# Low-rank norms spread between the value projections, and the norm over heads summed on four column groups with its factors applied in the second attention stage

**Profiler page.** How to read it: one execution, slowest core, us unless ns; L and a number is a source line. 1 busy time by engine, 2 the same in 40 slices (tenths; PEclk the granted TensorE clock), 3 DMA queues, 4 the chain that set the end, 5 groups by cost and what they waited for, 6 DMA issues and landing times.

```text
span 2161.6 us, 41220 instructions
## 1 busy us (share of the span) xinstructions
PE 2035.3 (94%) x18352; PEld 1763.6 (82%) x18352; DVE 1103.9 (51%) x1990; ACT 674.7 (31%) x1214; POOL 152.6 (7%) x145
## 2 busy tenths in 40 slices
PE   5997999999999999989998789999989999999998
PEld 3784444579999999989995378888956999999997
DVE  3225733256555562354545756877754655556323
ACT  3212534133333341232334424333212433324211
POOL 2000000000000000000003623222100000000000
PEclk7998989999999999999998879999999999999999
DMA  9023718222222212321210000000021222222222
GB/s 337 28 79 125 276 40 297 92 79 79 79 79 73 65 52 64 81 91 60 79 49 9 18 2 3 3 3 3 3 83 40 79 79 79 79 79 54 61 74 76
DMA packets 141505, 163.72 MB, mean 76 GB/s; under 512 B 2368, under 2 KB 106864, under 8 KB 141328
## 3 DMA queue, kind: packets, MB, share of 16 engines
q1 hardware_dynamic: 137872, 148.81, 21.1%
q0 software_dynamic: 3456, 12.28, 1.6%
HBM read 157.32 MB, written 3.75 MB: 75 GB/s over the span
## 4 chain that ended last, share of the span: by engine, by line
PE 85%; DVE 9%; DMA 2%; ACT 2%; issue 1%; POOL 0%; ACTq 0%; SPq 0%; DVEq 0%; POOLq 0%
PE ps L220 80%; DMA ring<-in_ada_w 1%; PE ps L1721 1%; DVE small L1244 1%; DVE work L2262 1%; DMA ring<-in_ffn_up 1%; PE ps L1137 1%; DVE work L490 1%; PE ps L341 1%; ACT work L1194 0%; DVE x_lo_r L496 0%; DMA ring<-in_l_w_out 0%; DVE work L2307 0%; PE ps L2039 0%; PE ps L2021 0%
## 5 line engine op out<-in xcount | busy, mean ns | idle before, releaser
L220 PE MATMUL ps<-x_hi_r,w_lo 128*128 128x320 f32 (+3 forms) x2240 | 520.9, 307 | 3.8 <-ACTq L204 2.8
L220 PE MATMUL ps<-x_lo_r,w_hi 128*128 128x320 f32 (+2 forms) x1664 | 391.8, 309 | 8.2 <-DVE g_lo L765 8.2
L220 PE MATMUL ps<-work 64*64 64x64 f32 (+7 forms) x4942 | 361.2, 269 | 38.0 <-ACT work L2182 9.1
L220 PE MATMUL ps<-x_hi_r,w_hi 128*128 128x320 f32 (+2 forms) x1664 | 394.9, 311 | 0.9 <-issue 0.9
L220 PEld LDWEIGHTS ps<-x_hi_r,w_lo 128*128 128x128 f32 (+1 forms) x2240 | 373.1, 187 | 5.9 <-ACTq L204 3.0
L220 PEld LDWEIGHTS ps<-work 64*64 64x64 f32 (+4 forms) x4942 | 234.0, 148 | 148.1 <-issue 90.0
L220 PEld LDWEIGHTS ps<-x_lo_r,w_hi 128*128 128x128 f32 x1664 | 284.5, 189 | 8.8 <-DVE g_lo L765 8.7
L220 PEld LDWEIGHTS ps<-x_hi_r,w_hi 128*128 128x128 f32 x1664 | 281.1, 188 | 1.4 <-issue 1.3
L596 DVE SCALAR_TENSOR_TENSOR work<-ps,par,work 128x511 f32<-128x511 f32 (+1 forms) x188 | 103.3, 549 | 268.2 <-ACT work L730 260.6
L643 DVE TENSOR_TENSOR w_lo<-ring,w_hi 128x1024 fp32r<-128x1024 f32 (+1 forms) x152 | 158.4, 1077 | 96.5 <-ACT w_hi L632 96.5
L730 ACT ACTIVATE work<-ps,par 128x640 f32<-128x640 f32 x88 | 77.9, 886 | 397.9 <-PE ps L220 397.9
(11 more groups left out here) (348 smaller groups left out, 2449.1 us busy)
## 6 DMA issues: line engine op xcount, KB each, us to landing
ring<-in_ada_w SPq DMA_DIRECT2D x24, 2048.0 KB, 7.9
ring<-in_ffn_up SPq DMA_DIRECT2D x44, 1024.0 KB, 7.0
ring<-in_ffn_down SPq DMA_DIRECT2D x16, 1408.0 KB, 6.8
ring<-in_l_w_in SPq DMA_DIRECT2D x11, 1024.0 KB, 5.1
ring<-in_l_w_out SPq DMA_DIRECT2D x4, 2048.0 KB, 9.0
ring<-in_l_w_in SPq DMA_DIRECT2D x3, 2048.0 KB, 9.0
h<-in_xT POOLq DMA_DIRECT2D x1, 2560.0 KB, 14.6
out_yT<-work POOLq DMA_DIRECT2D x2, 768.0 KB, 4.0
```

The source lines that it names most:

```text
L220: return pe.matmul(out, lhsT, rhs, start=first, stop=last)
```

**Timings so far.**

| quantity | value |
|---|---|
| time, median of 3 runs | 2162.46 us (2159.67 to 2165.41) |
| profiled execution: its time, its span | 2163.41 us, 2161.6 us |
| TensorE (PE) busy | 2035.3 us, 94% of the span |
| VectorE (DVE), ScalarE (ACT), GpSimd (POOL) busy | 1103.9, 674.7, 152.6 us |
| chain of work that ended last | PE 85%, DVE 9%, DMA 2%, ACT 2%, issue 1% |
| mean granted TensorE clock | 0.965 of full speed |
| `mix0` from its first value tile to its end | about 140 to 193 us |
| first attention stage | 193 to about 274 us |
| `up0` | about 274 to 321 us |
| second attention stage, to its last value product | 321 to about 390 us; PE busy 65.31 of the 69.00 us from 321 to 390 |

**Task.**

```python
def rmsnorm(x, g, eps=NORM_EPS):
    y = x * lax.rsqrt(jnp.mean(x * x, axis=-1, keepdims=True) + eps)
    return y * g

def even_mixer(hn, p, ctx, layer_idx):
    proj = hn @ p['w_in']
    qa, ka, va, q_down, ckv, kpe = jnp.split(proj, ...)        # 512, 512, 512, 192, 128, 32 columns
    qb = heads(rmsnorm(q_down, p['q_norm']) @ p['w_uq'], HB)   # low-rank norm 1
    ckv = rmsnorm(ckv, p['kv_norm'])                           # low-rank norm 2
    # latent tokens: 2-D rotation of q1, q2, k1, k2, of the 32 rotary columns of qb, and of kpe
    oa = attend(q1, k1a, v_all, sa) - lam * attend(q2, k2a, v_all, sa)
    oa = rmsnorm(oa, p['subln']) * (1.0 - lambda_init)         # norm over each head's 128 columns
    kv = (ckv_all @ p['w_ukv']).reshape(b, Lk, HB, NOPE + VB)
    ob = attend(concat(q_nope, q_pe), concat(k_nope, kpe_h), vb, (NOPE + ROPE_B) ** -0.5)
    return concat(oa, ob) @ p['w_out'], own
```

**Patch.** In `mix0` the first four rotations follow the four low-rank pieces (in banks 6 and 7), the others follow value tiles 0 to 2, and each step of the two norms (sums, root, spread, turn, scale) gets a place of its own between value tiles. The helpers `stats_act`, `stats_pe` and `stats_dve` go away. In `up0` the norm over heads is summed with 32 columns of ones for each head in a column group of its own, so that the sums stand as four rows of 640; root and reciprocal act on these rows. The factors are spread over partitions by a matmul with one column of the identity, broadcast (`sub_factor`), and multiplied in (`sub_scale_dve`) during the first five rounds of the second attention stage. Two query products and three squares move into the end of the first attention stage. The core of the diff:

```diff
...
+        ROT_BANK = (6, 7, 6, 7, 1, 3, 1, 3, 1)
+        def rotated(pe, m):
+            if m >= 2:
+                pe.wait_ge(sg("m0_roped"), m - 1)
+            if m < 8:
+                mm(pe, bank(ROT_BANK[m]), rotA[:, :], q(m, 0, NL) if m < 4 else kk_(m - 4, 0, NL)).then_inc(sg("m0_rot"), 1)
+            else:
+                mm(pe, bank(ROT_BANK[m], 512, 0, QK), rotB[0:QK, 0:QK], kpe_b[0:QK, 0:NL]).then_inc(sg("m0_rot"), 1)
+        def low_sums(pe, k):
+            srcs, mat = low_norms[2][k][0:2]
+            if k >= 1:
+                pe.wait_ge(sg("st_used"), k)
+            else:
+                pe.wait_ge(sg("m0_roped"), 4)
+            for j, (src, kk, *_) in enumerate(srcs):
+                c = 2 * k + j
+                pe.wait_ge(sg("st_sq"), c + 1)
+                token_sums(pe, 3, sqb[0:kk, (c % 2) * NT:(c % 2) * NT + NT], mat[0:kk, :], j == 0, j == len(srcs) - 1)\
+                    .then_inc(sg("st_sum"), 1)
+        def low_turn(pe, k):
+            pe.wait_ge(sg("st_rep"), k + 1)
+            turn_back(pe, 3, k % 2).then_inc(sg("st_turned"), 1)
...
-                for c0, c1 in cuts:
+                for i, (c0, c1) in enumerate(cuts):
                     pe.wait_ge(sg("m0_copied"), n - 2)
                     x_ready = (lambda k: pe.wait_ge(sg("x_lo"), k + 1)) if n == 4 else None
                     project_split(pe, n % 3, lambda k: wh[:, k, c0:c1], lambda k: wl[:, k, c0:c1], xh, xl, KT, x_ready, c1 - c0)\
                         .then_inc(sg("m0_prod"), 1)
                     n += 1
+                    if j == 2:
+                        if i == 0:
+                            pe.wait_ge(sg("m0_loaded"), 16 * 16)
+                        rotated(pe, i)
...
                 if tt == 0:
-                    pe.wait_ge(sg("m0_loaded"), 16 * 16)
                     pe.wait_ge(sg("m0_copied"), V0)
-                if tt == 2:
-                    stats_pe(pe, low_norms)
-                for m in range(2 * tt, min(2 * tt + 2, 9)):
-                    if m >= 2:
-                        pe.wait_ge(sg("m0_roped"), m - 1)
-                    if m < 8:
-                        mm(pe, bank(1 + 2 * (m % 2)), rotA[:, :], q(m, 0, NL) if m < 4 else kk_(m - 4, 0, NL))\
-                            .then_inc(sg("m0_rot"), 1)
-                    else:
-                        mm(pe, bank(1, 512, 0, QK), rotB[0:QK, 0:QK], kpe_b[0:QK, 0:NL]).then_inc(sg("m0_rot"), 1)
+                    low_sums(pe, 0)
+                    rotated(pe, 4)
+                    rotated(pe, 5)
+                elif tt == 1:
+                    low_turn(pe, 0)
+                    rotated(pe, 6)
+                    rotated(pe, 7)
+                elif tt == 2:
+                    low_sums(pe, 1)
+                    rotated(pe, 8)
+                    pe.wait_ge(sg("lam_prod"), 1)
+                    mm(pe, bank(5, 2), ones[0:64, :], small[0:64, 26:28]).then_inc(sg("lam_sum"), 1)
+                elif tt == 3:
+                    low_turn(pe, 1)
             released.append((sg("m0_prod"), n))
-            pe.wait_ge(sg("lam_prod"), 1)
-            mm(pe, bank(6, 2), ones[0:64, :], small[0:64, 26:28]).then_inc(sg("lam_sum"), 1)
...
-            stats_act(act, low_norms)
+            def squares(k):
+                for j, (src, kk, *_) in enumerate(low_norms[2][k][0]):
+                    c = 2 * k + j
+                    if c >= 2:
+                        act.wait_ge(sg("st_sum"), c - 1)
+                    for piece, a, b in src.pieces if src is ckv_new else ((src, 0, NT),):
+                        ins = act.activation(sqb[0:kk, (c % 2) * NT + a:(c % 2) * NT + b], piece, ACT.Square)
+                    ins.then_inc(sg("st_sq"), 1)
+            def low_root(k):
+                _, mat, scale, eps, _ = low_norms[2][k]
+                act.wait_ge(sg("st_sum"), 2 + k)
+                act.activation(root(k, 1), bank(6, NCH), ACT.Sqrt, bias=small[:, eps:eps + 1], scale=scale).then_inc(sg("st_root"), 1)
+            squares(0)
             for tt in range(5):
                 act.wait_ge(sg("m0_prod"), n + 1)
                 slot = tt if tt < 4 else 5
                 act.activation(v_b[:, 512 * slot:512 * slot + 512], bank(2 * (n % 3)), ACT.Copy).then_inc(sg("m0_copied"), 1)
                 n += 1
-            act.wait_ge(sg("lam_sum"), 1)
-            act.activation(small[:, 28:30], bank(6, 2), ACT.Exp).then_inc(sg("lam_exp"), 1)
+                if tt == 0:
+                    low_root(0)
+                    squares(1)
+                elif tt == 2:
+                    low_root(1)
+                elif tt == 3:
+                    act.wait_ge(sg("lam_sum"), 1)
+                    act.activation(small[:, 28:30], bank(5, 2), ACT.Exp).then_inc(sg("lam_exp"), 1)
...
-            for j in (2, 3):
-                for part in range(4):
-                    m0_w_lo(dve, j, part)
-            for m in range(9):
+            for part in range(4):
+                m0_w_lo(dve, 2, part)
+            def roped(m):
                 dve.wait_ge(sg("m0_rot"), m + 1)
                 if m < 8:
                     src = q(m, 0, NL) if m < 4 else kk_(m - 4, 0, NL)
-                    rope(dve, src, src, bank(1 + 2 * (m % 2)), cosA, sinA, ch, done=sg("m0_roped"))
+                    rope(dve, src, src, bank(ROT_BANK[m]), cosA, sinA, ch, done=sg("m0_roped"))
                 else:
                     x = kpe_b[64:QK, 0:NL]
-                    rope(dve, x, x, bank(1, 512, 64, QK), cosB, sinB, ch, 64, QK, done=sg("m0_roped"))
+                    rope(dve, x, x, bank(ROT_BANK[m], 512, 64, QK), cosB, sinB, ch, 64, QK, done=sg("m0_roped"))
                 dve.wait_ge(sg("m0_roped"), m + 1)
-                if m == 3:
-                    stats_dve(dve, low_norms, ch)
-            lp = par[0:64, PC["lam"]:PC["lam"] + 4].rearrange("p (a b) -> p a b", b=2)
-            dve.tensor_tensor(small[0:64, 26:28], lp[:, :, 0], lp[:, :, 1], ALU.mult).then_inc(sg("lam_prod"), 1)
+            def low_spread(k):
+                dve.wait_ge(sg("st_root"), k + 1)
+                ch(dve.reciprocal(root(k, 1), root(k, 1)))
+                spread(dve, k, k % 2, 1).then_inc(sg("st_rep"), 1)
+            def low_scale(k):
+                outs = low_norms[2][k][4]
+                dve.wait_ge(sg("st_turned"), k + 1)
+                for j, (out, in_, gain, kk) in enumerate(outs):
+                    for piece, a, b in out.pieces if out is ckv_new else ((out, 0, NT),):
+                        ins = dve.scalar_tensor_tensor(piece, piece, gain, pair_ap(3, a, b, 0, kk), ALU.mult, ALU.mult)
+                ins.then_inc(sg("st_used"), 1)
+            roped(0)
+            m0_w_lo(dve, 3, 0)
+            m0_w_lo(dve, 3, 1)
+            roped(1)
+            m0_w_lo(dve, 3, 2)
+            m0_w_lo(dve, 3, 3)
+            roped(2)
+            roped(3)
+            roped(4)
+            low_spread(0)
+            roped(5)
+            low_scale(0)
+            roped(6)
+            roped(7)
+            low_spread(1)
+            roped(8)
+            low_scale(1)
+            dve.wait_ge(sg("st_used"), 2)
...
+                if g == 1 and u < 2:
+                    pe.wait_ge(sg("u0_copied"), 13 + u)
...
+                    elif g == 1:
+                        pe.wait_ge(sg("sub_scaled"), 5)
...
-                        pe.wait_ge(sg("sub_scaled"), 4)
+                        pe.wait_ge(sg("head_root"), 1)
...
+                if g == 1 and hd < 0:
+                    sub_factor(pe, r)
+                if g == 0 and u == len(units):
+                    up0_query(pe, 0)
+                    up0_query(pe, 1)
...
+            if g == 0:
+                for hd in range(2):
+                    up0_query_act(act, hd)
+                for t in range(3):
+                    sub_square_act(act, t)
...
+                    if u < 5:
+                        sub_scale_dve(dve, u)
...
-        SUB_ROOT = 44
-        sub_square = lambda t: pr_b[:, NT * t:NT * t + NT]
-        sub_spread = lambda t: dT_b[:, NT * t:NT * t + NT]
-        def sub_turn(pe, t):
-            pe.wait_ge(sg("sub_spread"), t + 1)
-            if t >= 1:
-                pe.wait_ge(sg("sub_scaled"), t)
-            for c in range(NCH):
-                ins = pe.transpose(pair_ap(3, P * c, P * c + P), sub_spread(t)[:, P * c:P * c + P], ident[:, :])
+        SUB8_OF = small[:, SUB8:SUB8 + 1]
+        sub_square = lambda t, a=0, b=NT: merged(4 + t, a, b)
+        sub_rows = sqb[:, 0:NT]
+        def sub_factor(pe, i):
+            if i == 0:
+                pe.wait_ge(sg("sub_spread"), 1)
+            else:
+                pe.wait_ge(sg("sub_scaled"), i)
+            for t in ((i,) if i < 4 else range(4)):
+                to, a, b = (bank(6), 0, NL) if i < 4 else (bank(6)[:, P * t:P * t + P], NL, NT)
+                ins = mm(pe, to, ident[:, 32 * t:32 * t + 1].to_broadcast([P, P]), sub_rows[:, a:b])
             ins.then_inc(sg("sub_turned"), 1)
```

(143 more changed lines are left out.)

**After the run.** Change in run time: -1.4%.

The changed kernel takes 2132.66 us (median of 4 runs, 2129.59 to 2139.84); the kernel before, beside it, 2162.88 us. The ratio is 0.986, with a 95% interval from 0.9839 to 0.988: 30.2 us faster by the medians, 26 to 35 us by the interval. The profiled execution took 2139.84 us, the longest of the four, so its trace shows less than that.

The account below looks back on a forecast made before the run. Two stretches between dense stages were taken as bound by TensorE waiting on serial chains while its clock falls. Gains of 10.5 and 15 us less 2.5 us given back made 23 us, so 2139.5 us; range 2129 to 2150 us.

Parts of the forecast that it names:

- The low-rank norms spread between value tiles: First projection: rotations start four projections earlier, norm steps go between value tiles; gain about 10.5 us.
- 41 us against 52.5 us: First projection: five value tiles of about 5.5 us, nine rotations and some 4.5 us of norm work, against the time before.
- VectorE's work in that stretch: Rebuilt first projection: VectorE has about 29 us of work within about 41 us, enough room.
- small interleaved matmuls would keep the clock near 0.6: Both rebuilt stretches: their 75 us take about 50 us more, time about 2190 us; slower overall given 0.03.
- The stretch between the attention stages: Between the attention stages: TensorE's work about 34 us instead of 47 us, two query products some 2 us earlier; about 15 us gained.
- TensorE's remaining work: Between the attention stages: what TensorE still has to do sums to about 34 us instead of 47 us.
- group sums of 1.4 us: Between the attention stages: 6.31 us of one-column sums become matmuls on four column groups, about 1.4 us.
- reciprocal of 4 us: Norm over heads: reciprocal grows from 20 columns (0.28 us) to 640, an estimated 4 us, beside the value products.
- The factors moved into the second stage: Second attention stage: five factor products of 0.94 us, half of them hidden, give back about 2.5 us.
- The sum: Whole kernel: 10.5 + 15 - 2.5 = 23 us gained, so 2139.5 us.
- two terms: Gains forecast for the first projection, about 10.5 us, and between the attention stages, about 15 us.

**Why the prediction was right in its mechanism and some microseconds low.**

The main cause: TensorE no longer stands in serial chains with VectorE and ScalarE, and so neither waits nor falls to its half clock, in two places whose gains add. The projection part alone brought 11.7 us, the part between the attention stages alone 17.1 us, the whole 30.3 us, each by its ratio. In the projection 53.0 us at a granted clock of 0.87 became 42.5 us at 1.00; between the stages 47.0 us at 0.85 became 31.1 us at 1.00.

Places in two traces are compared by their distance from a common event ahead of the change, the rounding of the third weight block.

- **The low-rank norms spread between value tiles, forecast 10.5 us.** Right in kind, low in size: the first maximum of the first attention stage came 13.2 us earlier. With the norm steps put back into one block, 10.8 of the 13.2 us were lost; the earlier rotations and the moved chain for `lam`, the weight of the second attention map, brought the other 2.3 us together. The forecast set 41 us against 52.5 us, which is 11.5 us and not the 10.5 us that it went on with. In the traces the projection's chain ends 11.2 us earlier. What the forecast left out lies behind the projection's last matmul. Before, the chain for `lam` stood between the final rotation and the first scores, 1.49 us where now 0.71 us pass. The waits for the rotation and for that chain also had the attention stage start at the half clock, where eight records of scores took 2.55 us and now take 1.40 us. VectorE's work in that stretch, put at about 29 us, was 17.4 us; that it has room there was right.
- **The clock.** The forecast feared that small interleaved matmuls would keep the clock near 0.6. They did not: both rebuilt stretches show 1.00. How much of the cost of one block of norm steps was the clock was measured by filling the block's waits with six dead matmuls: the first maximum came 4.0 us earlier, and the matmuls after the block took 12.5 us instead of 16.4 us. So of the 10.8 us that the block costs, about 4 are the clock in the tiles after it, and the rest lies in the block itself, in its waits and half-speed steps; how much each of these two costs is not shown. With the block unfilled, the granted clock was 0.51 for 8.1 us of dense matmuls behind it (171.9 to 180.0 us) before it rose to 1.00. The Trainium skill, page "TensorE: Matmul & The Clock Gate", section "What's actually happening", says that the slow clock is the default and activity releases it; the trace agrees in that the clock rose again under dense matmuls.
- **The stretch between the attention stages, forecast 15 us.** By the places in the traces it was 17.4 us, from the transposes of the first stage's last unit of latent queries (12.6 us earlier than before) to the second stage's first maximum (30.0 us earlier). The mis-sized term is TensorE's remaining work, put at 34 us: it ran in about 31 us, all at 1.00. The forecast's group sums of 1.4 us took 1.28 us (before: 6.31 us), and its reciprocal of 4 us took 4.15 us, hidden beside the value products. With the factors alone put back ahead of the second stage, 8.4 of the 17.4 us were lost. Of the 9.0 us that stayed, 5.0 is what the sums shrank by; the other 4 belong by subtraction to the rotations and the order of the products, which no run separates.
- **The factors moved into the second stage, forecast to cost 2.5 us there.** Right: from its first maximum to that of its unit 6, a place behind all five factor rounds, the stage takes 20.6 us instead of 18.1 us. With the same five rounds put back ahead of the stage, unit 6 comes 8.4 us later than in the changed kernel. Each round then is a hand-over from TensorE (1.12 us) to VectorE (0.75 us) and back, about 1.96 us, and the stage's first scores run at a clock of 0.50 (2.34 us).
- **The sum.** Forecast 23 us and 2139.5 us; measured 30.2 us and 2132.66 us, inside the range. In the traces the changed kernel is ahead by 13.2 us at the first maximum, 12.6 us at the end of the first attention stage, 30.0 us at the first maximum of the second, 27.5 us at its unit 6, and 27.2 us at the first residual addition after the output projection. So two terms were 2.7 and 2.4 us too low, and 0.9 us went elsewhere. The 27.2 us lie inside the interval of the measured gain, 26 to 35 us; the 3.0 us up to the medians' 30.2 are not traced to any step.

From that addition to the end, where no line was changed, the two profiled executions drift together again by 3.5 us of their spans. The same 16,563 matmul records kept TensorE busy 3.7 us longer there (kernel before, then changed):

```profile
406.40:2161.60 1755.20, 1676.81 (x16563) 1549.37 (x16561) 936.54 (x1656) 536.89 (x906) 135.30 (x114) 0.97 0.18 54
```

```profile
379.40:2138.10 1758.70, 1680.49 (x16563) 1552.52 (x16561) 936.01 (x1656) 536.62 (x906) 135.10 (x114) 0.97 0.18 54
```

So the drift is matmuls that ran slower, not more waiting. The largest difference lies between 800 and 900 us behind that addition: the granted clock there was 0.80 in the kernel before and 0.76 in the changed one. Other runs drifted by 0.4 to 6.5 us over the same lines. Why the same code gets the low clock for longer in one execution than in another stays open.

**What to carry to other kernels.**

Look for stretches where an engine that should set the pace takes part in a chain of small dependent steps, and give each step a place of its own between pieces of dense work; price the gain by the waits in the chain, by its own matmuls at the low clock, and by the dense matmuls after it until the clock is back. A result that is only needed later, such as a row of factors, can be multiplied in where its reader's stage has slack: here it cost 2.5 us there and, with that paid, brought 8.4 us. When a part can't be spread, even dead matmuls in the waits may pay.

**What the runs showed of the hardware.**

- Dead work gained time: with the low-rank norms in one block, six spare matmuls put into its three waits cost nothing in the block (11.8 us against 12.1 us in the windows) and saved 3.9 us behind it, where the granted clock was 1.00 instead of 0.76.
- The clock stayed at half speed for 8.1 us of dense matmuls behind that block when its waits were not filled. In the block TensorE had waited three times, 1.4 to 1.8 us each.
- Four column groups ran the norm's sums nearly at once. Eight float32 products, four of 512 columns and four of 128, took 1.28 us; eight query products with the same column counts, which use 96 of TensorE's columns each, took 4.98 us one after another, 3.9 times as long. The Trainium skill, page "TensorE: Matmul & The Clock Gate", section "Measured speedup vs the span model", gives 2.38 times for three column tiles; no run here has three.
- VectorE's reciprocal took 4.15 us for 640 columns, where a maximum over 640 takes 0.82 us. The Trainium skill, page "VectorE: DVE Perf Modes", section "First, the fixed hardware budget", says that it runs as an iterative divide; that fits the trace, where each column cost about five times as much.
- The start of the program varies: the third weight block was rounded between 87.1 and 92.4 us in the seven profiled executions; the spread is there already when the activations are rounded (47.3 to 52.5 us), ahead of all that the change touches.
